# Eight-core Hymba layer: gate projection 12 behind the first outputs, scans ahead of weight rows, copies of y earlier

## The chip, the cores and the metric

The kernel runs on all 8 NeuronCores of one Trainium2 chip. Each core has a TensorE (PE in the profile; its weight loads are PEld), a VectorE (DVE), a ScalarE (ACT), a GpSimd (POOL) and a SyncE (SP) that issues the DMAs. The time is the device time of the slowest core, in microseconds. Each engine works through its own list of instructions in the order in which the program wrote them; engines meet only at semaphores.

## The reference, cut to what matters

One layer: a normed input is projected into `u`, two gates, `q`, `k` and `v`; an S5 branch (a diagonal state space model) and a windowed attention branch are gated, joined, projected and normed again.

```python
z = _rmsnorm(h, norm_g[l]) @ w_in[l]
u, g_ssm, q, k, v, g_attn = jnp.split(z, SPLITS, axis=-1)
# S5: bu = u B per group; s[t] = A s[t-1] + bu[t]; y = Re(C s) + D u
y = jax.nn.gelu(y)
y_ssm = y * jax.nn.sigmoid(y @ glu_w + glu_b) * jax.nn.silu(g_ssm)
# attention: 128-key window, bias, one sink per head
m = jnp.maximum(jnp.max(s, axis=-1, keepdims=True), sink)
p = jnp.exp(s - m)
probs = p / (jnp.sum(p, axis=-1, keepdims=True) + jnp.exp(sink - m))
y_attn = (probs @ v) * jax.nn.silu(g_attn)
h = h + jnp.concatenate([y_ssm, y_attn], axis=-1) @ w_out[l]
```

## The kernel before

Each core owns 512 of the 4096 tokens. A first part (`past`, to about 265 us) reduces the earlier tokens to a start state; the second (`own_tokens`) computes the core's own tokens and is what the change touches. There the weights of the input projection come in eight pieces. For each piece ScalarE squares it (`square_piece`), TensorE sums the squares over partitions (`spread_energy`), VectorE makes a scale of it (`scale_piece`), and then, row by row, ScalarE rounds a row to float16 (`piece_hi`) and VectorE the remainder (`piece_lo`). `project(n)` multiplies a piece with the tokens, 24 matmuls of 128x512; `move(n)` copies its result out of the accumulator. `project(12)` uses piece 6, `project(13)` and `project(14)` piece 7; all three make attention gates.

The S5 branch runs in four quarters of eight groups. `drive_quarter(q)` (TensorE, line 1274) drives a quarter and `move_drive(q)` (ScalarE, 1482) copies it. `turns` is the list d0, s0, d1, s1, d2, s2, d3, s3: `turn(2q)` turns the drive of quarter q, `turn(2q+1)` its scanned state (TensorE, 1285). `scan_quarter(2q)` (VectorE, 1659 to 1672) needs both the copied drive and `turn(2q)`; `finish_state(2q+1)` (1678) needs `turn(2q+1)`. `outputs(q)` (TensorE, 1297 and 1298, 32 short matmul passes) needs the finished state; `move_y(q)` (ScalarE, 1486) copies it, and SyncE writes it to DRAM (1179) and reads it back in another layout (1172) for the GELU (1551).

Attention takes four tiles of 128 queries: `scores(n)` (TensorE, 1313), `soften(n)` (VectorE, first line 1687), `exponent(n)` (ScalarE, 1490), `inverse(n)` (VectorE), a product on GpSimd (`norm`), `turn_weights(n)` (1327), `move_weights(n)` and `values(n)`. `scores(n+1)` waits for the first instruction of `soften(n)`, which frees the scores' PSUM.

Nothing reorders these lists: the order in each engine's block is written out by hand. Two limits bind across the engines. A row of `piece_lo` waits for the same row of `piece_hi`, which stands in ScalarE's list wherever it was written, and `project(13)` waits for all eight rows:

```python
pe.wait_ge(self.w_lo_done, KT * (p + 1))      # project(n) of piece p
v.wait_ge(self.w_hi_done, KT * p + k + 1)     # piece_lo, row k
sp.wait_ge(proj_done, last_use(6) + 1)        # SyncE, ahead of the first load of w_out
```

The last of these waits for `project(12)`; the stores of y stand behind it on SyncE.

Of the kernel before, what the change touches and what calls it, by code (L numbers as in the profile page):

```python
# [25 lines left out]
ALU = mybir.AluOpType  # L26
ACT = mybir.ActivationFunctionType
AX = mybir.AxisListType.X
MUL, ADD, SUB = ALU.mult, ALU.add, ALU.subtract
# [4 lines left out]
KT = D // P  # L34
# [85 lines left out]
class Layer:  # L120
# [895 lines left out]
    def own_tokens(self):  # L1016
        nc, i, self.stage = self.nc, self.i, "own"
        s = self.s
        with ExitStack() as ctx:
# [47 lines left out]
            minus_sink = sb("minus_sink", [P, 8])  # L1067
# [136 lines left out]
            def _(pe):  # L1204
                def project(n, part=None):
                    p, kind, c = uses[n]
                    _, w_hi, w_lo = self.piece(p)
                    pe.wait_ge(self.w_lo_done, KT * (p + 1))
                    if n >= 2:
                        pe.wait_ge(moved, n - 1)  # L1210
                    out = acc[:, n % 2, :]
                    own = ((self.own_hi, w_hi), (self.own_hi, w_lo), (self.own_lo, w_hi))
                    before = ((self.halo_part(0), w_hi), (self.halo_part(0), w_lo), (self.halo_part(1), w_hi))
                    last_step = 3 * KT - 1
                    if kind == "v":
                        for t in range(PAIRS):
                            for m, (k, x, w) in enumerate((k, x, w) for k in range(KT) for x, w in own):
                                last = nc.tensor.matmul(out[:, t * P:(t + 1) * P], x[:, k, t * P:(t + 1) * P], w[:, k, P:2 * P],
                                                        start=m == 0, stop=m == last_step)
                    elif kind == "halo":  # L1220
                        for m, (k, x, w) in enumerate((k, x, w) for k in range(KT) for x, w in before):
                            nc.tensor.matmul(out[:, 0:CHUNK], w[:, k, 0:P], x[:, k, :], start=m == 0, stop=m == last_step)
                        for m, (k, x, w) in enumerate((k, x, w) for k in range(KT) for x, w in before):
                            last = nc.tensor.matmul(out[0:CHUNK, CHUNK:CHUNK + P], x[:, k, :], w[:, k, P:2 * P], start=m == 0,
                                                    stop=m == last_step)
                    else:
                        c0 = c % 2 * P
                        for m, (k, x, w) in enumerate((k, x, w) for k in range(KT) for x, w in own):
                            if part is None or m * 2 // (last_step + 1) == part:
                                last = nc.tensor.matmul(out, w[:, k, c0:c0 + P], x[:, k, :], start=m == 0, stop=m == last_step)  # L1230
                        if part == 0:
                            return
                    last.then_inc(proj_done, 1)
# [31 lines left out]
                def drive_quarter(q):  # L1265
                    if q == 0:
                        pe.wait_ge(in_moved, GROUPS // 4)
                        pe.wait_ge(self.u_loaded, 16 * STEP)
                        pe.wait_ge(state0_ready, 1)
                    if q >= 2:  # L1270
                        pe.wait_ge(drive_moved, q - 1)
                    for a in range(QUARTER):
                        g = q * QUARTER + a
                        last = nc.tensor.matmul(d_ps[:, q % 2, a * STEPS:(a + 1) * STEPS], w_in[:, g, :], self.u_own[:, g, :],
                                                start=True, stop=True)
                    last.then_inc(driven, 1)

                def turn(n):

                    kind, q = turns[n]  # L1280
                    if n >= 2:
                        pe.wait_ge(j_used, n - 1)
                    pe.wait_ge(*((drive_moved, q + 1) if kind == "d" else (spread, q + 1)))
                    x = drive[q % 2] if kind == "d" else sin_part[q % 2]
                    nc.tensor.matmul(j_ps[:, n % 2, :], self.cst[:, TURN:TURN + P], x.rearrange("p g k -> p (g k)"), start=True,  # L1285
                                     stop=True).then_inc(j_done, 1)
# [122 lines left out]
                drive_quarter(1)  # L1409
                turn(0)  # L1410
                project(11)
                drive_quarter(2)
                project(12)
                turn(1)
                turn(2)
                outputs(0)
                drive_quarter(3)
                turn(3)
                turn(4)
                pe.wait_ge(moved, 12)  # L1420
                self.spread_energy(pe, 7, last_top_ps)
                outputs(1)
                turn(5)
                turn(6)
                outputs(2)
                scores(0)
                project(13)
                turn(7)
                scores(1)
                outputs(3)  # L1430
                scores(2)
                turn_weights(0)
                scores(3)
# [22 lines left out]
            def _(act):  # L1456
# [27 lines left out]
                def move_y(q):  # L1484
                    act.wait_ge(y_done, q + 1)
                    nc.scalar.copy(ys[:, q, :], y_ps[:, q % 2, :]).then_inc(y_moved, 1)
# [41 lines left out]
                self.weights_hi(act, glu_weights, 0, 0, 0)  # L1528
                self.weights_hi(act, glu_weights, 0, 1, 0)
                move(11)  # L1530
                move_drive(2)
                move(12)
                move_y(0)
                self.square_piece(act, 7)
                move_drive(3)
                move_y(1)
                self.piece_hi(act, 7)
                self.square_weights(act, out_weights, slice(0, early_rows), 0, w_out_early)
                move_y(2)
                self.weights_hi(act, glu_weights, 0, 2, 0)  # L1540
                self.weights_hi(act, glu_weights, 0, 3, 0)
                move(13)
                exponent(0)
                move_y(3)
                exponent(1)
                exponent(2)
                exponent(3)
# [58 lines left out]
            def _(v):  # L1606
# [118 lines left out]
                                                   apply_absolute_value=True))  # L1725

                c.link(nc.vector.memset(rho[:, :, 0:1], 0.0))
                ts(minus_sink[:, :], sink, -1.0, None, MUL, ALU.bypass)
                output_powers()
                prepare(3)  # L1730
                v.wait_ge(line_done, 1)
# [16 lines left out]


                scan_quarter(0)  # L1750
                v.wait_ge(moved, 11)
                measure_gate(slice(0, 2))
                finish_state(1)
                scan_quarter(2)
                measure_gate(slice(2, 4))
                finish_state(3)
                self.weights_lo(v, glu_weights, 0, 0, 0)
                self.weights_lo(v, glu_weights, 0, 1, 0)
                scan_quarter(4)
                finish_state(5)  # L1760
                self.scale_piece(v, 7, last_top_ps)
                self.piece_lo(v, 7)
                scan_quarter(6)
                v.wait_ge(bias_in, 16 * 8)
                v.wait_ge(mask_loaded, 16)
                soften(0)
                finish_state(7)
                soften(1)
                inverse(0)
                self.weights_lo(v, glu_weights, 0, 2, 0)  # L1770
# [200 lines left out]
```

## Time and profile before

| what | value |
|---|---|
| median of 2 runs | 498.82 us (498.16 to 499.49) |
| the profiled execution's own time | 498.6 us |
| its span on the slowest core (core 6) | 496.7 us |
| PE / DVE / ACT / POOL busy, share of the span | 84% / 74% / 51% / 35% |
| spans of the eight cores | 482.0 to 496.7 us |

The span runs from the first to the last instruction; 1.9 us of the execution's own time lie around it. All times below are microseconds from the start of the span. The granted clock is TensorE's: 1.00 is 2.4 GHz and 0.50 is 1.2 GHz.

### The profile page before, as it was taken

How to read it: one execution, taken by the hardware profiler on the slowest of the kernel's cores; microseconds unless marked ns; L12 is line 12 of the kernel's file. 1: busy time of each engine (PE TensorE's matmuls, PEld its weight loads, DVE VectorE, ACT ScalarE, POOL GpSimd, SP SyncE). 2: the span in 40 equal slices, each digit the busy share in tenths (PEclk: the TensorE clock that was granted, in tenths of full speed). 3: DMA queues.
4: the chain of work that ended last, by engine and by line, in shares of the span. 5: the costliest groups of instructions: out<-in, count | busy, mean ns of one | idle time of the engine just before them, and what ended most of it. 6: DMA issues, size and time to landing. Idle time of an engine off the chain costs nothing. (4 is left out here: it accounts for less than half of the span.)

```text
span 496.7 us, 5948 instructions; the slowest of 8 cores (482.0 to 496.7 us)
## 1 busy us (share of the span) xinstructions
PE 418.4 (84%) x2115; PEld 230.8 (46%) x2115; DVE 366.7 (74%) x594; ACT 253.8 (51%) x413; POOL 172.3 (35%) x173
## 2 busy tenths in 40 slices
PE   0298799888899999977849999799897997598994
PEld 0133344333455555544514474655585584144441
DVE  0566748989876879596899898895956978849552
ACT  3775569887744432522314555528123756837221
POOL 0001304731164263276759999280000033300000
PEclk9999999999899999997959999999768959699999
DMA  8998697745454222200069036242312325300052
GB/s 203 334 319 271 181 368 249 232 170 181 160 208 181 120 86 84 84 23 21 21 221 141 9 50 209 24 73 86 127 22 43 65 42 207 133 1 1 0 179 76
DMA packets 25333, 64.64 MB, mean 130 GB/s; under 512 B 14280, under 2 KB 16136, under 8 KB 19528
## 3 DMA queue, kind: packets, MB, share of 16 engines
q1 hardware_dynamic: 25304, 64.26, 42.1%
q8 instruction: 17, 0.28, 0.2%
q14 instruction: 12, 0.10, 0.1%
HBM read 58.20 MB, written 4.61 MB: 126 GB/s over the span
## 5 line engine op out<-in xcount | busy, mean ns | idle before, releaser
L881 PE MATMUL past_acc<-all_weights 128*128 128x512 f16 x448 | 135.2, 387 | 12.8 <-ACT past_u L449 7.5
L881 PE MATMUL past_acc<-all_weights,past_ring_lo 128*128 128x512 f16 x224 | 84.5, 382 | 0.3 <-DVE past_ring_lo L553 0.3
L1230 PE MATMUL own_acc<-all_weights 128*128 128x512 f16 x312 | 71.8, 389 | 7.6 <-PEq L270 7.2
L881 PEld LDWEIGHTS past_acc<-all_weights 128*128 128x128 f16 x448 | 44.0, 101 | 66.1 <-issue 11.7
L250 ACT ACTIVATE all_weights<-all_weights,all_gain_scaled 128x256 f16<-128x256 f32 (+1 forms) x64 | 31.9, 529 | 54.5 <-DVE all_weights L258 28.2
L258 DVE SCALAR_TENSOR_TENSOR all_weights<-all_weights,all_gain_scaled 128x256 f16<-128x256 f32 (+1 forms) x64 | 52.4, 865 | 6.9 <-ACT all_weights L250 6.7
L1230 PEld LDWEIGHTS own_acc<-all_weights 128*128 128x128 f16 x312 | 31.0, 101 | 45.2 <-issue 12.0
L424 ACT ACTIVATE past_tok<-past_tok 128x1024 f32<-128x1024 f32 x32 | 33.4, 1045 | 13.4 <-DMA past_tok<-in_x_tok 13.4
L881 PEld LDWEIGHTS past_acc<-all_weights,past_ring_lo 128*128 128x128 f16 x224 | 21.9, 98 | 27.4 <-DVE past_ring_lo L553 0.8
L1891 POOL TENSOR_TENSOR own_toeplitz<-own_toeplitz,own_m 128x1024 f32<-128x1024 f32 x4 | 8.0, 2007 | 74.9 <-DVE own_m L1700 74.9
L891 PE MATMUL past_v_ps<-past_u,past_powers 128*128 128x224 f32 x128 | 29.1, 362 | 5.5 <-DVE past_tok L690 5.3
L449 ACT ACTIVATE past_u<-past_acc,past_unscale 128x512 f32<-128x512 f32 x26 | 17.5, 677 | 29.7 <-PE past_acc L881 29.7
L690 DVE TENSOR_TENSOR past_spun<-past_v_ps,past_e_cs 128x448 f32<-128x448 f32 x42 | 24.0, 616 | 11.5 <-PE past_v_ps L891 11.4
L823 POOL TENSOR_TENSOR past_spun<-past_spun 128x448 f32<-128x448 f32 (+2 forms) x24 | 21.4, 892 | 27.2 <-DVE past_spun L690 25.9
L823 POOL TENSOR_TENSOR past_tok<-past_tok 128x448 f32<-128x448 f32 (+2 forms) x33 | 25.2, 765 | 14.4 <-DVE past_tok L690 12.7
L781 POOL TENSOR_TENSOR past_energy<-past_token_ms 128x1 f32<-128x1 f32 x11 | 4.8, 439 | 68.3 <-ACT past_tok L424 68.3
L891 PEld LDWEIGHTS past_v_ps<-past_u,past_powers 128*128 128x128 f32 x128 | 23.7, 191 | 9.5 <-DVE past_tok L690 7.3
L553 DVE SCALAR_TENSOR_TENSOR past_ring_lo<-past_raw_two,past_guard,all_weights 128x2048 f16<-128x2048 f32 x9 | 21.9, 2437 | 6.5 <-ACT all_weights L434 6.5
L1366 PE MATMUL own_d_ps<-all_weights,own_toeplitz 128*128 128x512 f16 x96 | 22.2, 379 | 2.3 <-DVE all_weights L1011 2.3
L945 PE MATMUL past_acc<-all_weights 128*128 128x512 f16 x96 | 23.7, 402 | 0.0
L1915 POOL TENSOR_TENSOR own_stat<-own_stat,all_cst 128x1 f32<-128x1 f32 x4 | 2.2, 554 | 57.8 <-DVE own_stat L1861 57.8
L206 ACT ACTIVATE all_weights<-all_weights 128x1024 bf16<-128x1024 f32 (+1 forms) x16 | 18.6, 1161 | 7.1 <-DMA all_weights<-in_w 6.5
(280 smaller groups left out, 828.9 us busy)
## 6 DMA issues: line engine op xcount, KB each, us to landing
past_tok<-in_x_tok SPq DMA_DIRECT2D x16, 1024.0 KB, 7.8
past_raw_two<-in_x_t SPq DMA_DIRECT2D x11, 1024.0 KB, 6.7
all_weights<-in_w SPq DMA_DIRECT2D x9, 1024.0 KB, 5.3
all_weights<-in_x_t SPq DMA_DIRECT2D x5, 1024.0 KB, 7.1
past_u<-rows SPq DMA_DIRECT2D x4, 768.0 KB, 8.5
all_weights<-in_w_out SPq DMA_DIRECT2D x1, 2560.0 KB, 8.9
own_cos<-in_x_own SPq DMA_DIRECT2D x4, 512.0 KB, 7.4
out<-own_sin SPq DMA_DIRECT2D x8, 256.0 KB, 2.0
```

What stands on the lines that cost most here:

```text
L206: self.nc.scalar.activation(unused, raw[:, half * KT // 2:(half + 1) * KT // 2, :].rearrange("p k m -> p (k m)"), ACT.Square, accum_out=se ...
L250: self.nc.scalar.activation(hi[:, k, :], raw[:, k, :], ACT.Identity, scale=self.gain_scaled[:, p, k:k + 1]).then_inc(self.w_hi_done, 1)
L258: self.nc.vector.scalar_tensor_tensor(out=lo[:, k, :], in0=raw[:, k, :], scalar=self.gain_scaled[:, p, k:k + 1], in1=hi[:, k, :], op0=MUL, ...
L424: last = nc.scalar.activation(tok[:, b % 2, n], tok[:, b % 2, n], ACT.Square, accum_out=token_ms[:, b, n:n + 1])
L553: nc.vector.scalar_tensor_tensor(out=x_lo(b), in0=raw[b % 3], scalar=guard[:, b, 0:1], in1=x_hi(b), op0=MUL, op1=SUB).then_inc(lo_ready, 1)
L690: last = nc.vector.tensor_tensor(spun[:, x * 2 * HALF * GROUP:(x + 1) * 2 * HALF * GROUP].rearrange("p (g b h) -> p g b h", g=2, b=HALF), ...
L823: adding.link(nc.gpsimd.tensor_tensor(x[:, :, 0:half], x[:, :, 0:half], x[:, :, left - half:left], ADD))
L881: last = nc.tensor.matmul(acc[:, t % 2, :], x[:, b % 2, k, at], w[:, k, :], start=m == 0, stop=m == len(steps) - 1)
L891: last = nc.tensor.matmul(v_ps[:, n % 2, e * HALF * GROUP:(e + 1) * HALF * GROUP], powers[:, gr].rearrange("p v n -> p (v n)"), u[:, half ...
L945: last = nc.tensor.matmul(acc[:, o % 2, :], w[:, k, o * P:(o + 1) * P], x[:, k, :], start=m == 0, stop=m == len(steps) - 1)
L1230: last = nc.tensor.matmul(out, w[:, k, c0:c0 + P], x[:, k, :], start=m == 0, stop=m == last_step)
L1366: last = nc.tensor.matmul(out_ps[t % 2][:, half, :], c[:, k, t * P:(t + 1) * P], w[:, k, half * 512:half * 512 + 512], start=k == 0 and n ...
```

## The change

Only the order of calls changes, on three engines; no instruction is added or dropped. On TensorE `drive_quarter(2)` and `project(12)` move from ahead of `turn(1)` to behind `outputs(0)`, `drive_quarter(3)` behind `outputs(1)`, and `turn(7)` and `outputs(3)` ahead of `scores(0)` and `project(13)`. On VectorE the scans and states move ahead of the weight rows and the two maxima of the gate, and `minus_sink` from the head of the list to just ahead of `soften(0)`. On ScalarE the copies of y move forward, and those of quarters 2 and 3 stand between the second and third row of piece 7.

```diff
 # TensorE
                 turn(0)
                 project(11)
-                drive_quarter(2)
-                project(12)
                 turn(1)
                 turn(2)
                 outputs(0)
-                drive_quarter(3)
+                drive_quarter(2)
+                project(12)
                 turn(3)
                 turn(4)
+                outputs(1)
+                drive_quarter(3)
                 pe.wait_ge(moved, 12)
                 self.spread_energy(pe, 7, last_top_ps)
-                outputs(1)
                 turn(5)
                 turn(6)
                 outputs(2)
+                turn(7)
+                outputs(3)
                 scores(0)
                 project(13)
-                turn(7)
                 scores(1)
-                outputs(3)
                 scores(2)
 # ScalarE
                 move(11)
+                move_y(0)
                 move_drive(2)
+                self.square_piece(act, 7)
                 move(12)
-                move_y(0)
-                self.square_piece(act, 7)
+                move_y(1)
                 move_drive(3)
-                move_y(1)
-                self.piece_hi(act, 7)
+                self.piece_hi(act, 7, range(0, 2))
+                move_y(2)
+                move_y(3)
+                self.piece_hi(act, 7, range(2, KT))
                 self.square_weights(act, out_weights, slice(0, early_rows), 0, w_out_early)
-                move_y(2)
...
                 exponent(0)
-                move_y(3)
                 exponent(1)
 # VectorE
-                ts(minus_sink[:, :], sink, -1.0, None, MUL, ALU.bypass)
                 output_powers()
...
                 scan_quarter(0)
+                finish_state(1)
+                scan_quarter(2)
                 v.wait_ge(moved, 11)
                 measure_gate(slice(0, 2))
-                finish_state(1)
-                scan_quarter(2)
-                measure_gate(slice(2, 4))
                 finish_state(3)
+                scan_quarter(4)
                 self.weights_lo(v, glu_weights, 0, 0, 0)
                 self.weights_lo(v, glu_weights, 0, 1, 0)
-                scan_quarter(4)
                 finish_state(5)
+                scan_quarter(6)
                 self.scale_piece(v, 7, last_top_ps)
+                finish_state(7)
                 self.piece_lo(v, 7)
-                scan_quarter(6)
+                measure_gate(slice(2, 4))
+                ts(minus_sink[:, :], sink, -1.0, None, MUL, ALU.bypass)
                 v.wait_ge(bias_in, 16 * 8)
                 v.wait_ge(mask_loaded, 16)
                 soften(0)
-                finish_state(7)
                 soften(1)
```

On TensorE, from `turn(0)` to the start of `outputs(0)`, before (1230 are the projections 11 and 12, 1274 is `drive_quarter(2)`, 1285 are turns):

```order
L1285 MATMUL own_j_ps<-own_mixed,all_cst 128x512
L1230 MATMUL own_acc<-all_weights 128x512 x24
L1274 MATMUL own_d_ps<-all_u_own,own_w_in 128x64 x8
L1230 MATMUL own_acc<-all_weights 128x512 x24
L1285 MATMUL own_j_ps<-own_mixed,all_cst 128x512 x2
L1297 MATMUL own_y_ps<-all_u_own,own_toeplitz 128x64
L1298 MATMUL own_y_ps<-own_mixed,own_ca 128x64
```

The same place in the changed kernel:

```order
L1285 MATMUL own_j_ps<-own_mixed,all_cst 128x512
L1230 MATMUL own_acc<-all_weights 128x512 x24
L1285 MATMUL own_j_ps<-own_mixed,all_cst 128x512 x2
L1297 MATMUL own_y_ps<-all_u_own,own_toeplitz 128x64
L1298 MATMUL own_y_ps<-own_mixed,own_ca 128x64
```

and, in the changed kernel, the end of `outputs(0)` and what now stands ahead of `turn(3)` and `turn(4)`:

```order
L1298 MATMUL own_y_ps<-own_mixed,own_ca 128x64
L1274 MATMUL own_d_ps<-all_u_own,own_w_in 128x64 x8
L1230 MATMUL own_acc<-all_weights 128x512 x24
L1285 MATMUL own_j_ps<-own_mixed,all_cst 128x512 x2
L1297 MATMUL own_y_ps<-all_u_own,own_toeplitz 128x64
```

Between projection 11 and `turn(1)` nothing is left, and between `outputs(0)` and `turn(3)` there is now `drive_quarter(2)` with projection 12, where `drive_quarter(3)` stood.

On ScalarE, from the copy of projection 11 on (1486 are the copies of y, 1482 copies of a drive, 206 the squares and 250 the rows of piece 7, 1472 the copies of projections), as a difference:

```order
+L1486 COPY all_bc<-own_y_ps 128x512
 L1482 COPY own_mixed<-own_d_ps 128x512
+L206 ACTIVATE all_weights,all_energy<-all_weights 128x1024 x2
 L1472 ACTIVATE past_gate_attn<-own_acc,all_top 128x512
 L1486 COPY all_bc<-own_y_ps 128x512
-L206 ACTIVATE all_weights,all_energy<-all_weights 128x1024 x2
 L1482 COPY own_mixed<-own_d_ps 128x512
-L1486 COPY all_bc<-own_y_ps 128x512
-L250 ACTIVATE all_weights<-all_weights,all_gain_scaled 128x256 x8
+L250 ACTIVATE all_weights<-all_weights,all_gain_scaled 128x256 x2
+L1486 COPY all_bc<-own_y_ps 128x512 x2
+L250 ACTIVATE all_weights<-all_weights,all_gain_scaled 128x256 x6
```

The eight rows of piece 7 stood together; now the copies of y of quarters 2 and 3 stand behind the second of them.

On VectorE, around the weight rows of piece 7 (225 to 238 are `scale_piece`, 258 is `piece_lo`, 1678 or now 1679 is `finish_state`, 1659 begins a scan), before:

```order
L1678 TENSOR_TENSOR own_mixed<-own_mixed,own_j_ps 128x512
L225 TENSOR_SCALAR all_top<-own_acc,all_gain_most 128x1
L227 TENSOR_SCALAR all_top<-all_top 128x1
L230 TENSOR_SCALAR all_top<-all_top 128x1
L233 RECIPROCAL all_top<-all_top 128x1
L235 TENSOR_SCALAR all_gain_scaled<-all_par,all_top 128x8
L238 TENSOR_SCALAR all_top<-all_top 128x1
L258 SCALAR_TENSOR_TENSOR all_weights<-all_weights,all_gain_scaled 128x256 x8
L1659 COPY own_rho<-all_small 128x8x63
```

and in the changed kernel, where 1673 is the end of the last scan, 1720 the second maximum, 1610 `minus_sink` and 1688 the start of `soften(0)`:

```order
L1673 TENSOR_TENSOR own_mixed<-own_mixed,own_sin 128x512
L225 TENSOR_SCALAR all_top<-own_acc,all_gain_most 128x1
L227 TENSOR_SCALAR all_top<-all_top 128x1
L230 TENSOR_SCALAR all_top<-all_top 128x1
L233 RECIPROCAL all_top<-all_top 128x1
L235 TENSOR_SCALAR all_gain_scaled<-all_par,all_top 128x8
L238 TENSOR_SCALAR all_top<-all_top 128x1
L1679 TENSOR_TENSOR own_mixed<-own_mixed,own_j_ps 128x512
L258 SCALAR_TENSOR_TENSOR all_weights<-all_weights,all_gain_scaled 128x256 x8
L1720 TENSOR_REDUCE own_gate_most<-past_gate_ssm 128x2
L1610 TENSOR_SCALAR own_minus_sink<-all_par 128x8
L1688 TENSOR_TENSOR own_toeplitz<-own_d_ps,past_bias 128x1024
```

The scale and the rows of piece 7 stood between the third state and the last scan; now the scale stands behind the last scan and the rows behind the last state.

## Rows read from the trace of the kernel before

**Rows 1.** Cores: span and mean granted clock of the fastest.

```profile
core 7: 482.0 us, clock 0.955
```

**Rows 2.** TensorE in order of time, core 6: start, length, line, shape, count, idle before.

```profile
338.01 1.12 PE L1285 MATMUL own_j_ps<-own_mixed,all_cst 128*128 128x512 f32 x2 [0.50 <-ACT own_mixed L1482]
338.97 5.34 PE L1230 MATMUL own_acc<-all_weights 128*128 128x512 f16 x24
344.15 1.89 PE L1274 MATMUL own_d_ps<-all_u_own,own_w_in 128*128 128x64 f32 x16
...
353.56 2.46 PE L1285 MATMUL own_j_ps<-own_mixed,all_cst 128*128 128x512 f32 x4 [2.34 <-DVE own_mixed L1672]
...
369.40 0.41 PE L1297 MATMUL own_y_ps<-all_u_own,own_toeplitz 128*128 128x64 f32 x2
```

**Rows 3.** VectorE in order of time, core 6, same columns.

```profile
368.07 0.69 DVE L1678 TENSOR_TENSOR own_mixed<-own_mixed,own_j_ps 128x512 f32<-128x512 f32 x1 [5.69 <-PE own_j_ps L1285]
...
370.30 0.42 DVE L1659 COPY own_rho<-all_small 128x504 f32<-128x504 f32 x1
...
375.10 0.69 DVE L1672 TENSOR_TENSOR own_mixed<-own_mixed,own_sin 128x512 f32<-128x512 f32 x1
...
378.09 0.69 DVE L1678 TENSOR_TENSOR own_mixed<-own_mixed,own_j_ps 128x512 f32<-128x512 f32 x1 [2.30 <-PE own_j_ps L1285]
...
394.33 1.23 DVE L1687 TENSOR_TENSOR own_toeplitz<-own_d_ps,past_bias 128x1024 f32<-128x1024 f32 x1 [0.21 <-DVE own_mixed L1678]
...
402.79 1.22 DVE L1687 TENSOR_TENSOR own_toeplitz<-own_d_ps,past_bias 128x1024 f32<-128x1024 f32 x1 [2.29 <-PE own_d_ps L1313]
```

**Rows 4.** Chain that ended last, core 6: start, length, engine, tile, line.

```profile
362.73 3.41 PE own_d_ps L1274 x16
...
384.33 0.48 DVE all_weights L258
...
393.52 0.61 DVE own_mixed L1678
...
399.73 3.02 PE own_d_ps L1313 x16
```

**Rows 5.** Core 6 by stretch: mean, busy PE, PEld, DVE, ACT, POOL, clock, DMA.

```profile
344.00:354.00 10.00, 7.66 (x43) 4.41 (x42) 6.96 (x10) 4.91 (x6) 0.00 (x0) 1.00 0.19 54
354.00:368.00 14.00, 14.00 (x55) 11.75 (x54) 7.92 (x11) 4.13 (x8) 0.00 (x0) 0.53 0.32 93
```

**Rows 6.** Core 7 at its first outputs and second scan, same columns.

```profile
349.00:363.00 14.00, 13.06 (x92) 10.67 (x90) 13.06 (x20) 4.67 (x9) 0.00 (x0) 1.00 0.32 95
```

**Rows 7.** Core 2: ten us by stretch, and projection 13 behind them, from TensorE's list.

```profile
375.00:385.00 10.00, 10.00 (x49) 9.54 (x47) 8.45 (x20) 8.08 (x13) 0.00 (x0) 0.50 0.06 11
...
385.08 6.48 PE L1230 MATMUL own_acc<-all_weights 128*128 128x512 f16 x24
```

**Rows 8.** ScalarE in order of time, core 6.

```profile
362.77 0.58 ACT L1486 COPY all_bc<-own_y_ps 128x512 f32<-128x512 f32 x1 [8.01 <-PE own_y_ps L1298]
...
373.20 0.58 ACT L1486 COPY all_bc<-own_y_ps 128x512 f32<-128x512 f32 x1 [6.43 <-PE own_y_ps L1298]
380.13 0.91 ACT L250 ACTIVATE all_weights<-all_weights,all_gain_scaled 128x256 f16<-128x256 f32 x2 [6.35 <-DVE all_top L238]
...
390.97 1.28 ACT L1490 ACT_TABLE_LOAD   x1
...
410.63 0.21 ACT L1490 ACTIVATE own_m<-own_m 128x8 f32<-128x8 f32 x1 [1.65 <-DVE own_m L1695]
...
413.94 1.28 ACT L1551 ACT_TABLE_LOAD   x1
```

**Rows 9.** SyncE in order of time, core 6.

```profile
351.25 0.33 SPq L1175 DMA_DIRECT2D all_weights<-in_w_out  x1
...
405.39 0.34 SPq L1172 DMA_DIRECT2D own_w_in<-y_t  x1
```

**Rows 10.** The page's DMA issues: count, size of one, time to landing.

```profile
all_weights<-in_w_out SPq DMA_DIRECT2D x1, 2560.0 KB, 8.9
```

## The prediction

> **What bounds the kernel now.** I read the chain of waits first, then each engine in order of time from the first scan on, then the clock by stretch, all on core 6, the slowest. From 348 to about 394 VectorE and TensorE hand the S5 work to and fro: a scan, a turn, a state, outputs, the next scan. From 390 to 414 the softmax of the four tiles does the same with TensorE and ScalarE. Three things are to be seen. First, projection 12 costs nothing today: projection 11 ends at 344.3, and TensorE then has `drive_quarter(2)` and projection 12 to do while the first scan runs on VectorE; it waits only 2.3 us for that scan's end at 353.5 [rows 2]. Second, where VectorE does wait is ahead of the second state, 5.7 us until `turn(3)` is done [rows 3], and TensorE was not idle then: it had outputs(0), `drive_quarter(3)` and the turn to do, busy for 14.00 of 14.00 us at a granted clock of 0.53 [rows 4, 5]. Third, the eight weight rows of piece 7 are complete at 384.8 [rows 4], which releases projection 13 under the last scan.
>
> **The change, step by step.** What stands ahead of the first scan is the same, so its end at 353.5 is the fixed point. I follow core 6 and give a full-clock and a half-clock price where rows show both.
>
> Step 1, to the second state. TensorE now has nothing from 344.3 to 353.5, 9.2 us idle in place of 2.3. Then it does turns 1 and 2, outputs(0), `drive_quarter(2)`, projection 12 and `turn(3)`, all ahead of the state for which VectorE waits. At full clock: two turns 1.9 (338.01 to 338.97, twice), outputs 3.8 (369.40 to the copy at 373.20), drive 1.9, projection 5.3, and 1.1 for the turn with its end: 14.0 [rows 2, 8]. At half: outputs 6.8 (356.0 to the copy at 362.77), drive 3.4, a turn 1.9 (366.14 to the state at 368.07), three of them 5.7 [rows 2, 3, 4, 8], and a projection wholly at half, which no row shows, doubled to 10.7: 26.6. The state begins at 367.6 or at 380.2, against 368.07. I take the middle, 373.9: core 6 did this kind of work at 0.53, core 7 at 1.00 [rows 5, 6], and a projection that met its core at half clock took 6.5, not 10.7 [rows 7]. That is 5.8 later than before.
>
> Step 2, to the last state. On VectorE: a state 0.7, a scan 5.5 (370.30 to 375.79), two weight rows and a state 2.2 (368.07 to 370.30), the last scan 5.5, and the scale of piece 7, 1.3 (378.09 to the first row at 380.13, less the state) [rows 3, 8]: 15.2. TensorE fits outputs(1), `drive_quarter(3)` and two turns beside it. The last state begins at 389.1, where it began at 393.5 [rows 4]: 4.4 earlier. This is where the change does what it says.
>
> Step 3, the weight rows. VectorE's `piece_lo` now needs ScalarE's third row, which stands behind the copy of y of quarter 3, so behind outputs(3). The state ends at 389.8; outputs(3) took 5.6 before (394.13 to 399.73) [rows 4]; the copy takes 0.7 with its start; the other six rows go at 0.53 each plus 0.45 at the end (eight of them from 380.13 to 384.81) [rows 4, 8], 3.6. The rows are complete at 399.7 against 384.8: 14.9 later.
>
> Step 4, projection 13 and the second scores. Projection 13 now has no scan beside it and stands ahead of scores(1). It costs 5.3 at full clock, 10.7 doubled; TensorE idles ahead of it, so I take the middle, 8.0: 407.7. Scores cost 3.0 at half [rows 4], halved 1.5 at full; 2.3 gives 410.0. `soften(1)` begins at 410.1 against 394.33 [rows 3]: 15.8 later. The first `soften`, the second maximum (about 1.2, as an instruction over as many elements [rows 3]) and `minus_sink` (under 0.42, a far larger copy [rows 3]) stand beside projection 13 and cost nothing; were that cover gone they would cost 1.6.
>
> Step 5, given back. Outputs(3) no longer stands between scores(1) and scores(2). Before, VectorE waited 2.3 for the third tile's scores [rows 3]; that goes. Next late there is ScalarE's first exponent: a copy and a table take it to 409.7 behind projection 13, and an exponent lasts 3.3 (410.63 to 413.94) [rows 8], so it ends at 413.0, about when `soften(1)` does. So the third `soften` is 15.8 - 2.3 = 13.5 later. From there the order is the one of before, and the 94 us behind 402.79 move as they are.
>
> The sum: 498.6 + 13.5 = 512.1 on the profiled execution's own time, which lies 0.2 under the median of the runs shown. **I forecast 512.**
>
> Costed at nothing: the rest of VectorE's reordering, and SyncE. Its first load of w_out waits for projection 12, so it moves from 351.25 to about 373, with the stores of y behind it [rows 9]. It lands 8.9 later [rows 10] and is first used behind the eighth weight row, near 400. The last copy of y, near 396, is past that wait, and its load, some 6 us behind, has until the GELU, near 427. Without that cover it would cost up to those 9 us.
>
> A rule of the Trainium skill speaks for a smaller loss. The granted clock of core 6 was 0.53 while TensorE was busy all the time [rows 5]. The page "TensorE: Matmul & The Clock Gate" (section "What's actually happening") has the clock follow how busy TensorE has been, so that activity releases the throttle. By that rule the clock would return early in outputs(0), and step 1 would end near its lower end, 367.6, with the sum near 506. The row of core 6 disagrees; core 7, busy for 13.06 of 14.00 at 1.00 [rows 6], does not.
>
> **The rivals.** One, not slower: the clock recovers. If turns and outputs run at full speed and projection 13 too, step 1 ends at 367.6, the last state at 383.5, the rows at 391.6 (outputs 3.8), projection 13 at 396.9 and the scores at 398.4, so `soften(1)` is 4.2 late. The 2.3 goes off, and the first exponent, ending at 402.2, holds the third `soften` about 1 longer: 2.9 late, 501.5, inside what a measurement can tell from no change (about 2%, 10 us). It decides from the point at which the two middles of steps 1 and 4 lose some 4 us together. For it: core 7, whose span is 482.0 [rows 1, 6]. Against it: 9.2 us of idle time on all eight cores, and the time is that of the slowest.
>
> Two, faster: the round trip of y through DRAM ends the stage. Then the last state, 4.4 earlier, carries the end: 494.2. Against it: the last load of y was issued at 405.39 [rows 9], and ScalarE was in exponents until its table load at 413.94 [rows 8]; y was waiting for ScalarE.
>
> Three, slower still: half clock through all of projection 12. The state is at 380.2, 6.3 more, and the sum 518.4.
>
> **How the numbers follow.** The forecast (508.8 and more, with the third rival in its upper part) gets 0.70, the clock that recovers 0.26, the round trip 0.02, and no effect at all, because what is moved turns out hidden, 0.02. The range leaves out the fullest recovery and what lies under it, and little above the third rival: 502 to 519. The forecast's cases are slower by over 2%; a sliver of the recovery, 0.01, may pass 508.8 too, and half of the round trip's 0.02 may be over 2% faster: slower 0.71, within 2% 0.28, faster 0.01.
>
> **What would show it.** TensorE idle from 344 to 353.5, and a granted clock well under 1.00 behind it on the slowest core. The second state near 374 and not 368; the last one near 389 and not 393.5, so earlier in spite of it. ScalarE's third row of piece 7 behind a copy of y; the eighth of VectorE's at 400 and not 385; projection 13 alone on TensorE ahead of scores(1); the second `soften` some 16 us late and the third some 14. I am wrong if the clock stays at 1.00 there, if the second `soften` starts before 400, or if the 94 us behind the third `soften` shrink.

## The result, and the profile after

The changed kernel takes 516.02 us (median of 11 runs), the kernel before 498.37 us beside it. The ratio is 1.0316, with a 95% interval from 1.0278 to 1.0354: slower. The profiled execution took 515.66 us, its span 513.7 us. In some executions of either kernel cores run at a lowered clock throughout; the ratios leave such executions out as far as they could be told apart (so 1.0316 is not the quotient of the two medians), and where an experiment below names fewer than eight cores, the others ran so and are left out.

The slowest core is now core 7, not core 6, and no core has a span under 500 us (in the kernel before, the shortest was 482.0 [rows 1]):

```profile
core 6: 504.3 us, clock 0.923
core 7: 513.7 us, clock 0.919
```

TensorE on core 7 in order of time (the columns of [rows 2]; behind line 1544 most lines of the changed file are one higher):

```profile
353.27 3.78 PE L1285 MATMUL own_j_ps<-own_mixed,all_cst 128*128 128x512 f32 x4 [9.25 <-DVE own_mixed L1673]
...
363.56 3.62 PE L1274 MATMUL own_d_ps<-all_u_own,own_w_in 128*128 128x64 f32 x16
366.98 6.38 PE L1230 MATMUL own_acc<-all_weights 128*128 128x512 f16 x24
373.20 1.88 PE L1285 MATMUL own_j_ps<-own_mixed,all_cst 128*128 128x512 f32 x4
...
397.48 3.09 PE L1313 MATMUL own_d_ps<-past_k,past_q 64*128 64x128 f32 x16
401.67 7.78 PE L1230 MATMUL own_acc<-all_weights 128*128 128x512 f16 x24 [1.10 <-DVE all_weights L258]
409.38 1.71 PE L1313 MATMUL own_d_ps<-past_k,past_q 64*128 64x128 f32 x16
...
422.61 4.96 PE L1230 MATMUL own_acc<-all_weights 128*128 128x512 f16 x12
```

The 9.25 us of idle time ahead of the first turns are the first scan, under which `drive_quarter(2)` and projection 12 used to run; projection 12 now runs at 367, between the first outputs and `turn(3)`. Projection 13 takes 7.78 us, and `scores(1)` stands behind it.

VectorE on core 7 (1673 is the end of a scan, 1679 is `finish_state`, 1688 begins a `soften`, 1609 an `inverse`, 1796 is the maximum of y):

```profile
352.53 0.69 DVE L1673 TENSOR_TENSOR own_mixed<-own_mixed,own_sin 128x512 f32<-128x512 f32 x1
...
374.32 0.69 DVE L1679 TENSOR_TENSOR own_mixed<-own_mixed,own_j_ps 128x512 f32<-128x512 f32 x1 [11.28 <-PE own_j_ps L1285]
...
389.71 0.69 DVE L1679 TENSOR_TENSOR own_mixed<-own_mixed,own_j_ps 128x512 f32<-128x512 f32 x1 [0.20 <-PE own_j_ps L1285]
390.55 0.88 DVE L258 SCALAR_TENSOR_TENSOR all_weights<-all_weights,all_gain_scaled 128x256 f16<-128x256 f32 x2
398.61 0.88 DVE L258 SCALAR_TENSOR_TENSOR all_weights<-all_weights,all_gain_scaled 128x256 f16<-128x256 f32 x2 [7.18 <-ACT all_weights L250]
...
400.73 0.88 DVE L258 SCALAR_TENSOR_TENSOR all_weights<-all_weights,all_gain_scaled 128x256 f16<-128x256 f32 x2 [0.18 <-ACT all_weights L250]
...
411.12 1.22 DVE L1688 TENSOR_TENSOR own_toeplitz<-own_d_ps,past_bias 128x1024 f32<-128x1024 f32 x1 [4.87 <-PE own_d_ps L1313]
...
414.80 0.17 DVE L1609 TENSOR_TENSOR own_m<-own_m 128x8 f32<-128x8 f32 x1 [0.80 <-ACT own_toeplitz L1492]
...
418.10 1.21 DVE L1688 TENSOR_TENSOR own_toeplitz<-own_d_ps,past_bias 128x1024 f32<-128x1024 f32 x1
...
438.70 0.28 DVE L1796 TENSOR_REDUCE own_y_top<-own_d_ps 128x1 f32<-128x128 f32 x1
```

Three waits take the place of the 5.69 and 2.29 of [rows 3]: 11.28 for `turn(3)`, 7.18 for ScalarE's third row, 4.87 for the second scores. ScalarE shows what stands ahead of that third row:

```profile
390.42 0.56 ACT L1486 COPY all_bc<-own_y_ps 128x512 f32<-128x512 f32 x1
397.58 0.59 ACT L1486 COPY all_bc<-own_y_ps 128x512 f32<-128x512 f32 x1 [6.60 <-PE own_y_ps L1298]
398.06 0.91 ACT L250 ACTIVATE all_weights<-all_weights,all_gain_scaled 128x256 f16<-128x256 f32 x2
```

The copy of y of quarter 3 waits 6.60 us for outputs(3). The chain of waits on core 7 (start, length, engine, tile, line) comes back to VectorE between the last state and the inverse of the first tile only for the weight rows:

```profile
390.45 0.69 PE own_y_ps L1297 x2
...
397.12 0.44 PE own_y_ps L1298 x2
...
401.67 7.79 PE own_acc L1230 x24
...
411.69 3.09 ACT own_toeplitz L1492 x16
...
415.29 2.35 POOL own_toeplitz L1892
```

Outputs(3), the copy, the weight rows, projection 13 and the first exponent now wait for one another in one row; before, on core 6, the weight rows ran ahead of the last scan, projection 13 beside it, and outputs(3) beside the softmax. Last, the clock by stretch (columns of [rows 5]). Core 7:

```profile
344.00:354.00 10.00, 0.75 (x2) 0.50 (x2) 6.50 (x9) 4.21 (x5) 0.00 (x0) 0.73 0.00 0
354.00:368.00 14.00, 14.00 (x55) 11.55 (x54) 7.17 (x10) 1.36 (x3) 0.00 (x0) 0.50 0.00 0
...
390.00:401.60 11.60, 10.11 (x48) 9.70 (x48) 3.91 (x10) 4.69 (x11) 0.00 (x0) 0.50 0.47 83
401.60:409.40 7.80, 7.73 (x25) 2.88 (x25) 4.45 (x8) 3.46 (x4) 0.00 (x0) 0.68 0.21 46
```

and core 6:

```profile
344.00:354.00 10.00, 3.73 (x6) 1.62 (x6) 7.28 (x13) 1.21 (x3) 0.00 (x0) 0.56 0.00 0
354.00:360.00 6.00, 6.00 (x50) 6.00 (x49) 5.79 (x7) 0.59 (x1) 0.00 (x0) 0.88 0.00 0
354.00:368.00 14.00, 14.00 (x86) 9.96 (x85) 7.41 (x11) 4.05 (x7) 0.00 (x0) 0.95 0.13 39
390.00:401.60 11.60, 10.50 (x39) 5.71 (x39) 7.09 (x13) 7.18 (x11) 0.00 (x0) 0.58 0.29 51
```

Both cores idled for about 9 us. Core 6 was back at 2.4 GHz early in its first outputs (0.88 from 354 to 360); core 7 did its turns, outputs and drive at 1.2 GHz (0.50 from 354 to 368). Around the last outputs both are at 1.2 GHz most of the time (0.50 and 0.58).

**The stage.** Cores start their scans at different times, so I compare kernels by one length: from the end of the first scan to the maximum of y (line 1796; 1795 before). On core 7 of the changed kernel it is 438.70 - 353.22 = 85.5. On core 6 of the kernel before it was 422.45 - 353.50 = 68.9:

```profile
352.81 0.69 DVE L1672 TENSOR_TENSOR own_mixed<-own_mixed,own_sin 128x512 f32<-128x512 f32 x1
...
422.45 0.28 DVE L1795 TENSOR_REDUCE own_y_top<-own_d_ps 128x1 f32<-128x128 f32 x1
```

Over the eight cores it was 59.3 to 68.9 before, mean 63.6, and is 78.4 to 85.5, mean 80.4. Those 16.8 us account for the loss.

### The profile page after: what moved, and what is told of

Its sections match the earlier page's. It is cut to its first block, busy times and chain, and to the rows that moved or that the text cites. A ratio compares the mean times of both kernels' runs of the same rounds, so it can differ in the third digit from the quotient of the medians.

```text
span 513.7 us, 5949 instructions; the slowest of 8 cores (502.9 to 513.7 us)
## 1 busy us (share of the span) xinstructions
PE 423.9 (83%) x2115; PEld 233.4 (45%) x2115; DVE 366.3 (71%) x594; ACT 253.8 (49%) x413; POOL 172.4 (34%) x173
## 4 chain that ended last, share of the span: by engine, by line
PE 24%; DVE 15%; issue 5%; ACT 5%; POOL 1%; DVEq 0%; POOLq 0%; ACTq 0%
PE own_acc L1230 9%; PE own_d_ps L1366 4%; DVE all_weights L258 3%; DVE own_mixed L1609 2%; PE own_j_ps L1366 2%; PE own_y_ps L1297 1%; ACT all_weights L250 1%; PE own_y_ps L1298 1%; PE own_j_ps L1285 1%; DVE own_ca L1627 1%; PE own_y_ps L1251 1%; PE own_acc L1356 1%; DVE all_lone L1809 1%; PE own_j_ps L1327 1%; DVE own_mixed L1671 1%
## 5 line engine op out<-in xcount | busy, mean ns | idle before, releaser
L1230 PE MATMUL own_acc<-all_weights 128*128 128x512 f16 x312 | 77.0, 409 | 8.3 <-PEq L270 7.2
L881 PEld LDWEIGHTS past_acc<-all_weights 128*128 128x128 f16 x448 | 43.9, 101 | 66.3 <-issue 11.9
L1230 PEld LDWEIGHTS own_acc<-all_weights 128*128 128x128 f16 x312 | 32.3, 106 | 49.8 <-issue 18.6
L690 DVE TENSOR_TENSOR past_spun<-past_v_ps,past_e_cs 128x448 f32<-128x448 f32 x42 | 24.0, 616 | 11.5 <-PE past_v_ps L891 11.4
L1366 PE MATMUL own_j_ps<-all_weights,own_toeplitz 128*128 128x512 f16 x96 | 22.2, 379 | 0.0
```

The costliest lines, as they stand in the source:

```text
L690: last = nc.vector.tensor_tensor(spun[:, x * 2 * HALF * GROUP:(x + 1) * 2 * HALF * GROUP].rearrange("p (g b h) -> p g b h", g=2, b=HALF), ...
L881: last = nc.tensor.matmul(acc[:, t % 2, :], x[:, b % 2, k, at], w[:, k, :], start=m == 0, stop=m == len(steps) - 1)
L1366: last = nc.tensor.matmul(out_ps[t % 2][:, half, :], c[:, k, t * P:(t + 1) * P], w[:, k, half * 512:half * 512 + 512], start=k == 0 and n ...
```

## The experiments

The table gives the mean of the stage, its range over the cores, and the time (that of the kernel before on the same chip behind the stroke). The stage is read from one profiled execution of each kernel, so a difference of one or two us between two rows decides little.

| kernel | stage, mean (range), us | time, us |
|---|---|---|
| before | 63.6 (59.3 to 68.9) | 498.37 |
| VectorE alone | 62.1 (58.6 to 63.9) | 500.61 / 500.07 |
| changed, both places undone | 65.9 (65.2 to 68.0) | 501.44 / 500.07 |
| projection 12 alone | 71.5 (69.8 to 72.2, four cores) | 509.26 / 503.42 |
| changed, outputs(3) later | 72.5 (70.4 to 76.0) | 505.59 / 500.07 |
| changed, projection 12 back | 75.0 (74.8 to 75.5) | 518.48 / 503.42 |
| changed, rows together | 79.3 (78.0 to 82.8, six cores) | 518.9 / 503.42 |
| changed | 80.4 (78.4 to 85.5) | 516.02 / 498.37 |
| changed, idle filled | 84.6 (two cores) | 524.05 / 503.42 |

Beside 503.42 the medians decide little (the kernel before had 496.65 at its lowest there); those four kernels are read by the stage.

**Projection 12 alone**, on the kernel before:

```diff
-                drive_quarter(2)
-                project(12)
                 turn(1)
                 turn(2)
                 outputs(0)
+                drive_quarter(2)
+                project(12)
                 drive_quarter(3)
```

> The kernel before with one part of the change alone: drive quarter 2 and projection 12 stand behind the first outputs on TensorE, all else as before. If the work on the path is what costs (the prediction's step 1), projection 12 and the second drive now stand with the third drive ahead of the turn for which VectorE waits: the second state starts 6 to 9 us later than in the kernel before, at 374 or more on the slowest core, and the time is 505 to 507. If only the clock costs, the idle stretch of 9.2 us is the same as in the changed kernel and the loss is nearly all there: 512 or more. If the loss lies in the later part alone (weight rows and projection 13), the time stays at 498 to 500.

The ratio, 1.0174 (0.9892 to 1.0455), settles nothing; lowest against lowest is 502.61 against 496.65, 6.0 us. The stage does: 71.5, so 7.9 more. VectorE on core 2 (1678 is `finish_state` here):

```profile
368.48 0.69 DVE L1678 TENSOR_TENSOR own_mixed<-own_mixed,own_j_ps 128x512 f32<-128x512 f32 x1 [7.79 <-PE own_j_ps L1285]
...
422.86 0.28 DVE L1795 TENSOR_REDUCE own_y_top<-own_d_ps 128x1 f32<-128x128 f32 x1
```

Its first scan ended at 350.9, so the second state begins 17.6 behind it, where the eight cores before had 9.0 to 14.6. On the mean it comes 6.7 later (17.7 against 11.1), within the 6 to 9 of the theory. On these four cores projection 12 took 5.34 us, as long as projection 11 in [rows 2], so its place costs even when it runs at full clock itself.

**Projection 12 back**, in the changed kernel: the two calls stand ahead of `turn(1)` again.

```diff
                 project(11)
+                drive_quarter(2)
+                project(12)
                 turn(1)
                 turn(2)
                 outputs(0)
-                drive_quarter(2)
-                project(12)
```

> The changed kernel with drive quarter 2 and projection 12 put back ahead of the second turn, all else as changed. If the prediction's steps hold, the second state starts 6 to 9 us earlier than in the changed kernel and the weight rows, still behind the last outputs, follow it; some is lost again to lower clocks further on: 506 to 511. If the idle stretch and its clock were the whole loss, it is gone: 499 to 502. If step 1 is of no account, nothing moves: 513 to 516.

The median settles nothing beside 503.42; the profiled run took 506.59, within the 506 to 511 expected. The second state comes 6.4 earlier on the mean (10.1 behind the scan, 16.6 in the changed kernel), the stage falls by 5.4, to 75.0, and keeps 11.4 of the loss. Core 3 shows where:

```profile
364.24 0.69 DVE L1679 TENSOR_TENSOR own_mixed<-own_mixed,own_j_ps 128x512 f32<-128x512 f32 x1 [2.39 <-PE own_j_ps L1285]
...
389.48 0.88 DVE L258 SCALAR_TENSOR_TENSOR all_weights<-all_weights,all_gain_scaled 128x256 f16<-128x256 f32 x2 [7.18 <-ACT all_weights L250]
```

The wait for `turn(3)` is down to 2.39, the 7.18 for the third row is untouched.

**Rows together**: all eight rows of piece 7 on ScalarE ahead of the copies of y of quarters 2 and 3.

```diff
-                self.piece_hi(act, 7, range(0, 2))
+                self.piece_hi(act, 7)
                 move_y(2)
                 move_y(3)
-                self.piece_hi(act, 7, range(2, KT))
```

> The changed kernel with ScalarE's eight rows of piece 7 together again, the copies of y of quarters 2 and 3 behind them. The eighth weight row of VectorE should be done some 7 us earlier, near 394 on the slowest core. Projection 13 stands behind the last outputs and the first scores on TensorE in any case, so by the prediction only the time between the end of those scores and the last row comes back: 2 to 4 us, 510 to 513. If the rows alone hold the softmax, all 7 come back: 506 to 508. If the place of the copies is of no account: 513 to 516.

The ratio, 1.0345 (1.0032 to 1.0659), settles nothing. The rows are complete 4.9 us behind the last state instead of 11.9. Projection 13 starts 10.8 behind it instead of 11.9, and the stage is 79.3: 7.0 us earlier rows are worth 1.1, where 2 to 4 were expected. VectorE on core 6 (1687 begins a `soften` here):

```profile
388.78 0.88 DVE L258 SCALAR_TENSOR_TENSOR all_weights<-all_weights,all_gain_scaled 128x256 f16<-128x256 f32 x2 [0.18 <-ACT all_weights L250]
395.85 1.23 DVE L1687 TENSOR_TENSOR own_toeplitz<-own_d_ps,past_bias 128x1024 f32<-128x1024 f32 x1 [4.85 <-PE own_d_ps L1313]
```

and TensorE:

```profile
392.52 3.09 PE L1313 MATMUL own_d_ps<-past_k,past_q 64*128 64x128 f32 x16
395.55 6.83 PE L1230 MATMUL own_acc<-all_weights 128*128 128x512 f16 x24
```

Projection 13 begins straight behind scores(0), with no wait: outputs(3) and scores(0) in TensorE's own list now end last. ScalarE's order was one of two bounds that ended within about a microsecond of each other.

**Idle filled**: 32 matmuls of 128x512 behind projection 11, in the stretch where TensorE idles; they write into the accumulator that projection 12 writes anew, so their results are not used.

```diff
                 project(11)
+                busy_work(32)
                 turn(1)
```

> The changed kernel with 32 extra matmuls of 128x512 in the idle stretch between projection 11 and the second turn, on operands of projection 12, into the accumulator that projection 12 writes anew; their result is not used. TensorE is idle for some 2 us there as in the kernel before, all else as changed. If the work on the path costs, the time stays within 3 us of the changed kernel: 511 to 516, the second state no more than 1 us earlier on cores on which projection 12 ran at full clock. If the clock that the idle stretch costs is the loss: 500 to 504.

The ratio is 1.0531 (1.0488 to 1.0574), but the slowest core of each execution had a mean granted clock of 0.87 to 0.89; cores 6 and 7 of the profiled one, at 0.92, tell more. Core 7 by stretch:

```profile
340.00:350.00 10.00, 7.66 (x33) 3.39 (x32) 6.50 (x9) 3.72 (x5) 0.00 (x0) 1.00 0.00 0
350.00:354.00 4.00, 4.00 (x16) 3.09 (x15) 3.67 (x7) 0.00 (x0) 0.00 (x0) 0.50 0.00 0
354.00:363.00 9.00, 9.00 (x40) 7.93 (x40) 3.50 (x4) 2.01 (x3) 0.00 (x0) 0.50 0.01 2
```

The clock stayed at 2.4 GHz through the gap, filled but for 2.3 us ahead of the turns as in [rows 2], and fell in the turns and outputs that followed. The second state comes 20.1 us behind the scan (16.6 in the changed kernel, mean), and the stage is 84.6, which neither expectation had. With the gap filled the loss is still there, so idle time in the gap is not the whole cause; whether the extra matmuls themselves brought the lower clock, no run tells.

**VectorE alone**, on the kernel before:

```diff
                 scan_quarter(0)
-                v.wait_ge(moved, 11)
-                measure_gate(slice(0, 2))
                 finish_state(1)
                 scan_quarter(2)
+                v.wait_ge(moved, 11)
+                measure_gate(slice(0, 2))
                 measure_gate(slice(2, 4))
                 finish_state(3)
+                scan_quarter(4)
                 self.weights_lo(v, glu_weights, 0, 0, 0)
                 self.weights_lo(v, glu_weights, 0, 1, 0)
-                scan_quarter(4)
```

> The kernel before with one part of the change alone: on VectorE the first state and the second scan stand directly behind the first scan, and the fifth and sixth quarter steps ahead of the two weight rows of the GLU; TensorE and ScalarE keep their old order. Theory (the loss is in where projection 12 and outputs(3) stand on TensorE, VectorE's order costs nothing): the stage from the end of the first scan to the maximum of y before the GELU stays at 63 to 64 us as before or shortens by 1 or 2, time 495 to 499. Rival (VectorE's new order itself costs, since work that filled its waits now stands behind them): stage 67 or more, time 503 and more.

The ratio is 0.9989 (0.9945 to 1.0033), the stage 62.1. The rival falls: this part of VectorE's new order costs nothing that the time can show. What VectorE still waits for is seen on core 2, its third `soften`, the same wait as in [rows 3]:

```profile
394.78 1.23 DVE L1687 TENSOR_TENSOR own_toeplitz<-own_d_ps,past_bias 128x1024 f32<-128x1024 f32 x1 [2.11 <-PE own_d_ps L1313]
```

**Outputs(3) later**: rows together as above, and the last outputs with their copy back where they were.

```diff
 # TensorE
                 turn(7)
-                outputs(3)
                 scores(0)
                 project(13)
                 scores(1)
+                outputs(3)
 # ScalarE
-                self.piece_hi(act, 7, range(0, 2))
+                self.piece_hi(act, 7)
                 move_y(2)
-                move_y(3)
-                self.piece_hi(act, 7, range(2, KT))
...
                 exponent(0)
+                move_y(3)
```

> The changed kernel with outputs(3) put back behind scores(1), the copy of y of quarter 3 back behind the first exponent, and the eight rows of piece 7 together on ScalarE; projection 12 stays behind the first outputs. Theory (outputs(3) and its copy ahead of projection 13 cost some 7 us, by TensorE's order more than by the copy): projection 13 starts some 5 us behind the last state instead of 12, the stage comes to 72 to 74 us in place of 80, time 506 to 509. Rival (the loss behind the last state is the half clock, which goes wherever the outputs stand): the stage stays at 78 to 80, time 513 to 516.

The time is 505.59 us, the ratio 1.0104 (1.0038 to 1.0170), the stage 72.5: 7.9 less than the changed kernel, 6.8 less than with the rows alone. TensorE on core 7, whose last state began at 384.35:

```profile
389.31 8.11 PE L1230 MATMUL own_acc<-all_weights 128*128 128x512 f16 x24 [2.48 <-DVE all_weights L258]
```

Projection 13 starts 5.0 behind the last state and still takes 8.11 us. The rival, that the half clock is the loss wherever outputs(3) stands, falls: the half clock is still there, the 7.9 us are not. Outputs(3) alone could not be put back, because its copy stands ahead of rows that projection 13 needs.

**Both undone**: the kernel above with projection 12 back ahead of `turn(1)`, by the two edits already shown.

> The changed kernel with both undone: projection 12 and drive_quarter(2) back ahead of turn(1), and outputs(3), its copy and the rows as in the run with outputs(3) later. What is left of the change is VectorE's order, turn(7) ahead of scores(0), and the copies of y 0 and 1 earlier. Theory (the two places add up and are the whole loss): stage 64 to 67 us, time 498 to 502. Rival (a third cost of some 5 us or more lies in what is left): stage 69 or more, time 504 and more.

The time is 501.44 us, the ratio 0.9994 (0.9954 to 1.0035), the stage 65.9. Besides what the expectation lists, `drive_quarter(3)` still stands behind `outputs(1)`. Core 7:

```profile
380.06 0.69 DVE L1678 TENSOR_TENSOR own_mixed<-own_mixed,own_j_ps 128x512 f32<-128x512 f32 x1 [0.20 <-PE own_j_ps L1285]
...
394.66 1.22 DVE L1687 TENSOR_TENSOR own_toeplitz<-own_d_ps,past_bias 128x1024 f32<-128x1024 f32 x1 [5.07 <-PE own_d_ps L1313]
```

The two places are the loss, to within what the time can tell. Put back one behind the other by the stage: 63.6, and 2.3 for what is left of the change, is 65.9; 6.6 for projection 12 makes 72.5; 7.9 for outputs(3), its copy and the rows makes 80.4. Taken in the other order they are 9.1 for outputs(3) and 5.4 for projection 12, so how much each place costs depends on the other. The 2.3 are not the front of VectorE's list (62.1 above). The trace points to the end of it: projection 13 now waits for rows that stand behind the last state, and VectorE waits 5.07 for the second scores, although the last state comes 26 us behind the first scan and not 37. No run separates this from the other moves that are left.

**Drive 3 ahead**: VectorE alone, and `drive_quarter(3)` ahead of `outputs(0)`, the first of two attempts at a kernel faster than both.

```diff
                 turn(2)
+                drive_quarter(3)
                 outputs(0)
-                drive_quarter(3)
```

> The kernel before with VectorE's new order at the front (as in the run of VectorE alone) and drive_quarter(3) one place earlier on TensorE, ahead of outputs(0). Theory (VectorE no longer waits long for the second state if less stands ahead of turn(3)): it starts 9 us behind the first scan on all cores, the stage is 60 to 63 us in place of 63.5, time 494 to 498, at best 0.8% under the kernel before. Rival (the drive costs outputs(0) and its copy as much as it gives): stage 63 to 65, time 498 to 500.

The time is 500.89 us beside 500.07, the stage 63.2 (62.1 with VectorE alone), and the second state still begins 10.2 to 14.7 behind the scan. The theory missed and the rival's stage of 63 to 65 came: the drive stands ahead of `turn(3)` in either place.

**Outputs(3) last**: VectorE alone, and the last outputs one place later still.

```diff
 # TensorE
                 scores(1)
-                outputs(3)
                 scores(2)
+                outputs(3)
 # ScalarE
                 exponent(0)
-                move_y(3)
                 exponent(1)
+                move_y(3)
```

> The kernel of the run of VectorE alone with outputs(3) one place later on TensorE, behind scores(2), and the copy of y of quarter 3 behind the second exponent. Theory (what is left of VectorE's waits is the third tile's scores standing behind outputs(3), 2.1 us): the third soften starts 6.1 to 6.3 us behind the second on all cores, the stage is 59 to 61 us against 62.1 there and 63.5 before, time 1.5 to 3 us under the kernel before (0.3 to 0.6%). Rival (outputs(3) holds the fourth scores and the later copy holds the GELU): stage 62 to 65, time as before or up to 2 us more.

The time is 506.14 us beside 501.38, the stage 66.3. The theory missed; the rival had the direction, and the loss is larger than the rival said. VectorE on core 2 (1708 is `move_weights`):

```profile
387.07 1.21 DVE L1687 TENSOR_TENSOR own_toeplitz<-own_d_ps,past_bias 128x1024 f32<-128x1024 f32 x1
...
393.84 1.22 DVE L1708 COPY own_w_in<-own_j_ps 128x1024 f32<-128x1024 f32 x1 [3.59 <-PE own_j_ps L1327]
396.87 1.23 DVE L1687 TENSOR_TENSOR own_toeplitz<-own_d_ps,past_bias 128x1024 f32<-128x1024 f32 x1 [1.80 <-PE own_d_ps L1313]
```

The third `soften` comes 6.1 behind the second, as the theory had it; the fourth then comes 9.8 behind the third (4.2 to 4.9 before). The wait for the scores moved by one tile, and ahead of it VectorE now waits 3.59 for `turn_weights(0)`, which stands behind outputs(3) as well. No version here beats the kernel before.

## Why the prediction was right, and where it missed

The forecast was 512, the time is 516.02: inside the range, and slower, in the main for the reasons given. That it came so close is in part luck: no core ran step 1 as forecast, and only the slowest came out near its middle. By its steps:

- **Step 1** put the second state at 373.9; it began at 374.32 on the slowest core. The middle that I took is made there of turns, outputs and the drive at half clock (3.78, some 6.7, 3.62) and a projection mostly at full (6.38). But the middle describes one core in eight. On the other seven the state began 15.8 to 16.1 us behind the scan, against 21.1 on core 7. There the first rival's clock did recover, and step 1 was some 4.5 too long.
- By the rule of "TensorE: Matmul & The Clock Gate" in the Trainium skill (section "What's actually happening"), that activity releases the throttle, the clock should be back early in outputs(0). The trace agrees on core 6 (0.88 from 354 to 360). It does not on core 7, at 0.50 while TensorE was busy for 14.00 of 14.00 us.
- **Step 2** holds: 15.4 us to the last state (15.2 forecast), which began at 389.71 (389.1).
- **Step 3** has the rows at 399.7; they were complete at 401.6. Outputs(3) was priced at 5.6, from a place where part of it ran at full clock; here it took from 390.45 to 397.58, 7.1, all at half. That term was 1.5 too small. And the step blamed ScalarE's third row alone. With the rows freed (rows together) only 1.1 us came back, since TensorE itself has outputs(3) and scores(0) ahead of projection 13. The rows came 1.9 later than forecast, and their delay was only half of the cause.
- **Step 4** took projection 13 at 8.0; it was 7.78, and the scores 1.71 (2.3). The second `soften` began at 411.12, forecast 410.1.
- **Step 5** missed. I gave 2.3 back and had the third `soften` 13.5 late; it is 15.3 late (418.10 against [rows 3]). The wait for the third scores did go, but ScalarE's first exponent, which I had ending together with `soften(1)`, ends 0.80 later, and VectorE's inverse and two weight rows stand behind it. The step also let the 94 us behind move unchanged. They grew by 1.7, against core 6 of the kernel before: 0.9 ahead of the maximum of y, where the first half of projection 14 took 4.96 us and not the 3.70 of the row below, and the rest behind it (75.0 us to the span's end on core 7, 74.25 before on core 6).

```profile
407.61 3.70 PE L1230 MATMUL own_acc<-all_weights 128*128 128x512 f16 x12
```

- So the sum is short by 1.8 up to the third `soften` and 1.7 behind it: 510.2 of span forecast, 513.7 measured.
- **Costed at nothing**: VectorE's new order at the front costs nothing (VectorE alone); its end, with the rows behind the last state, is where the trace points for the 2.3 that stay with both places undone, and I had that only as a part of step 3. SyncE's cover held: the first load of w_out was issued at 373.39 (forecast about 373), the last load of y at 403.25, and the GELU began at 430.23.

SyncE on core 7:

```profile
373.39 0.33 SPq L1175 DMA_DIRECT2D all_weights<-in_w_out  x1
...
403.25 0.34 SPq L1172 DMA_DIRECT2D own_w_in<-y_t  x1
```

- **The rivals.** The recovering clock came true in step 1 on seven cores and would have given 501.5; their stages are still 78.4 to 81.4, since steps 3 and 4 ran largely at half clock all the same (projection 13 took 7.6 on the mean of the eight). The round trip of y ended nothing. Projection 12 was on no core wholly at half.

Open is why core 7 alone kept 1.2 GHz until its projection 12. Two of eight cores did the same in the run with outputs(3) later (stages 76.0 and 75.9), so it belongs to no one core; no run here tells what decides it. In other executions of the changed kernel too one core's span stands apart (513.0 to 515.8 where the time was 515 to 517.8), and where none did (all at 511.4 or less) the time was 511.2 to 513.3; these left no trace.

## What to carry to other kernels

A projection that runs while TensorE would wait for VectorE's scan is free only in that place: before moving it, find the next result of TensorE that VectorE will wait for, and price the projection ahead of that. When a late operation has two causes that end together, undoing one shows next to nothing; undo both before calling either innocent. Earlier states bought nothing here (the last one came 26 us behind the first scan instead of 37 in the kernel with both places undone, and the time did not move), since the softmax behind them waits for projection 13 and the scores behind it.

## What the runs showed of the hardware

Keeping TensorE busy through the gap did not keep its clock. With the gap filled but for 2.3 us the granted clock was 1.00 up to 350 and 0.50 from 350 to 363, with TensorE busy in every microsecond from 350 on; with the gap idle, core 6 had 0.56 from 344 to 354 and 0.95 in the 14 us behind that. And the same instructions behind the same idle gap got 0.95 on core 6 and 0.50 on core 7 in the same execution; the second state came 16.0 us behind the scan on the one and 21.1 on the other.
